# Small per-round operations of a recurrent mixer moved between the steps of its level ladder

## The diff under test

The statistics tile `st` is 48 floats wide instead of 40. In each round the sum `kd[0]+kd[1]` and the product `r*r_k` move ahead of the masks. Their product, the end-state products `bg0` and the copy of a row tile move into the first half-level of the ladder, behind its additions; the low part of the mixed activations and the last product of the own-token term move into the second half-level. On TensorE the product with `blk1` moves from before the ladder into its second half-level, writes `bank[6]` instead of `bank[3]`, and the transposes of `bg0` move there too. ScalarE's copy of the transposes moves along, and its first copy into `U` also waits for `bg0`, which reads the same memory.

```diff
@@ -149,7 +149,7 @@
         csR = sb("csR", [P, 64])
         mixF = sb("mixF", [P, 12, 256])
         modT = sb("modT", [P, 6, KT, 2])
-        st = sb("st", [P, 40])
+        st = sb("st", [P, 48])
         so, sx = st[:, 0:8].rearrange("p (g n) -> p g n", g=2), st[:, 8:12].rearrange("p (g h) -> p g h", g=2)
         o_sum, o_ms, o_rstd, x_sum, x_ms, x_rstd = (st[:, 12 + 2 * n:14 + 2 * n] for n in range(6))
         bank = [ctx.enter_context(nc.psum_tensor(f"bank{i}", [P, NW], F32)) for i in range(8)]
@@ -609,9 +609,11 @@
                             for d in range(2):
                                 if w or not first:
                                     act.wait_ge(lv_U, n + (2 * w + d + 3))
+                                    if first and d == 0:
+                                        act.wait_ge(rw_bg, it + 1)
                                     act.activation(U[:, d], bank[d][:, 0:4 * HALF].rearrange("p (s t) -> p s t", s=4),
                                                    ACT.Copy).then_inc(lv_Us, 1)
-                            if w == 0 and first:
+                            if w == 1 and first:
                                 act.wait_ge(rw_bgT, it + 1)
                                 act.activation(bgt, bank[7][:].rearrange("p (d n j) -> p d n j", d=2, n=2),
                                                ACT.Copy).then_inc(rw_bgs, 1)
@@ -1086,10 +1088,6 @@
                                 e = mm(bank[6][:, n * P + h * RH:n * P + (h + 1) * RH], BF[:, d, 2 * g + h, 0:P],
                                        Vt[:, g, h * RH:(h + 1) * RH], g == 0, True)
                     e.then_inc(rw_R, 1)
-                    pe.wait_ge(rw_bo, it + 1)
-                    mm(bank[3][:, 0:256], blk1, flat(nrm[:])).then_inc(rw_bon, 1)
-
-                    pe.wait_ge(rw_bv, it + 1)
                     settle(pe)
 
                     def levels(n, m, v, first=False):
@@ -1128,6 +1126,9 @@
                                     for k in range(2):
                                         e = pe.transpose(bank[7][:, (2 * d + k) * P:(2 * d + k + 1) * P], bg0[:, d, k], ident)
                                 e.then_inc(rw_bgT, 1)
+                                pe.wait_ge(rw_bo, it + 1)
+                                pe.wait_ge(rw_Rs, it + 1)
+                                mm(bank[6][:, 0:256], blk1, flat(nrm[:])).then_inc(rw_bon, 1)
                             c0 = (0, 1, 2, 3, 4, 6, 8)[2 * v + w]
                             ada_chunks(qa + 4, c0, (0, 1, 2, 3, 4, 6, 8)[2 * v + w + 1], 4)
 
@@ -1151,6 +1152,7 @@
                             pe.wait_ge(rr_v, it * 4 + 3)
                             turn_rows(rows3[:, 0], 5).then_inc(rp_T, 1)
                             pe.wait_ge(rw_S1s, it + 1)
+                            pe.wait_ge(rw_bv, it + 1)
                             settle(pe)
                             for g in range(2):
                                 for h in range(2):
@@ -1630,6 +1632,9 @@
                     for d, mid in ((0, E2[:, 0, 1, 0:1]), (1, E1[:, 1, 1, 128:129])):
                         e = TS(S0s[:, d], bank[3][:, 256 + d * P:256 + (d + 1) * P], mid, None, ALU.mult)
                     e.then_inc(rw_S0s, 1)
+                    R.mark(TT(nrm[:], kd[:, 0], kd[:, 1], ALU.add))
+                    R.mark(TS(ksq[:], r_, dyn(col, f + COL_RK, 1), None, ALU.mult))
+                    R.sync()
 
                     for d in range(2):
                         dve.wait_ge(rw_A, it * 2 + (d + 1))
@@ -1642,20 +1647,22 @@
                                 e = dve.copy_predicated(dst[:, d, h:4:2], mask,
                                                         bank[AB_BANK[d][m][h]][:].rearrange("p (g t) -> p g t", g=2))
                             e.then_inc(done, 1)
-                    part = bass.ds(f * 3, 3)
-                    dve.wait_ge(mix_hi, it + 1)
-                    TT(actL[:, part], mixF[:, part], actH[:, part].bitcast(F32), ALU.subtract)
-                    R.mark(TT(nrm[:], kd[:, 0], kd[:, 1], ALU.add))
-                    R.step(TS(ksq[:], r_, dyn(col, f + COL_RK, 1), None, ALU.mult))
-                    TT(nrm[:], nrm[:], ksq[:], ALU.mult).then_inc(rw_bo, 1)
-                    for d, end in ((0, E1[:, 0, 0, 128:129]), (1, E2[:, 1, 0, 0:1])):
-                        TS(bg0[:, d, 0], be[:, d, 0], end, None, ALU.mult)
-                        e = TS(bg0[:, d, 1], ga[:, d, 0], end, None, ALU.mult)
-                    e.then_inc(rw_bg, 1)
-                    dve.wait_ge(rw_bon, it + 1)
-                    TT(flat(nrm[:]), bank[3][:, 0:256], flat(v_), ALU.mult).then_inc(rw_bv, 1)
-                    tile_done(qa + 2)
-                    dve.tensor_copy(rows3[:, 1], bank[7][:]).then_inc(rr_v, 1)
+                    def end_state():
+
+                        for d, end in ((0, E1[:, 0, 0, 128:129]), (1, E2[:, 1, 0, 0:1])):
+                            TS(bg0[:, d, 0], be[:, d, 0], end, None, ALU.mult)
+                            e = TS(bg0[:, d, 1], ga[:, d, 0], end, None, ALU.mult)
+                        e.then_inc(rw_bg, 1)
+
+                    def bonus():
+
+                        TT(nrm[:], nrm[:], ksq[:], ALU.mult).then_inc(rw_bo, 1)
+
+                    def mixed_low():
+
+                        part = bass.ds(f * 3, 3)
+                        dve.wait_ge(mix_hi, it + 1)
+                        TT(actL[:, part], mixF[:, part], actH[:, part].bitcast(F32), ALU.subtract)
 
                     def levels(n, m, v, first=False):
                         for w in range(2):
@@ -1669,6 +1676,15 @@
                                     dve.wait_ge(lv_XM, m + (2 * w + d - 1))
                                     TT(X[:, d], X[:, d], bank[2 + d][:].rearrange("p (s t) -> p s t", s=4),
                                        ALU.add).then_inc(lv_X, 1)
+                            if w == 0 and first:
+                                end_state()
+                                bonus()
+                                tile_done(qa + 2)
+                                dve.tensor_copy(rows3[:, 1], bank[7][:]).then_inc(rr_v, 1)
+                            if w == 1 and first:
+                                mixed_low()
+                                dve.wait_ge(rw_bon, it + 1)
+                                TT(flat(nrm[:]), bank[6][:, 0:256], flat(v_), ALU.mult).then_inc(rw_bv, 1)
                             if w == 0 and v < 2:
 
                                 dve.wait_ge(rp_T, it * 4 + v + 1)
```

## The computation

```python
def step(S, inp):
    r_t, w_t, k_t, v_t, kk_t, a_t = inp
    sa = jnp.einsum('bhij,bhj->bhi', S, -kk_t)
    S = (S * w_t[:, :, None, :] + sa[..., None] * (kk_t * a_t)[:, :, None, :]
         + v_t[..., None] * k_t[:, :, None, :])
    return S, jnp.einsum('bhij,bhj->bhi', S, r_t)
...
for d in range(2):
    ...
    kd = hs(k * (1.0 + (a - 1.0) * f('rwkv_k_a')))
    yd, Sd = rwkv_scan(rh, hs(decay), kd, vh, kk, hs(a), s0[:, d], reverse=(d == 1))
    ys.append(yd)
    bonuses.append(jnp.sum(rh * kd * r_k, axis=-1, keepdims=True) * vh)
    states.append(Sd)
y = ys[0] + ys[1]
...
out = (yn + (bonuses[0] + bonuses[1]).reshape(b, n, D_RWKV)) * g
```

## The kernel as it stood

| | |
|---|---|
| time, median of 3 | 2980.71 us (2976.76 to 2982.94) |
| profiled execution: time, span | 2983.82 us, 2982.0 us |
| granted TensorE clock, mean | 0.967 |
| TensorE matmul busy | 2812.3 us, 94% |
| VectorE busy | 1619.4 us, 54% |
| ScalarE busy | 1105.5 us, 37% |
| GpSimd busy | 138.5 us, 5% |
| HBM | 201 GB/s over the span |

### Its profile

One profiled execution on the slowest core, in us unless ns is written; L12 is line 12 of the kernel. 1 busy time (PEld: TensorE's weight loads), 2 busy tenths in 40 slices (PEclk: granted clock), 3 DMA queues, 4 the chain that ended last, 5 costly groups with the idle time before them and its releaser, 6 DMA issues. The chain is left out here.

```text
span 2982.0 us, 43393 instructions
## 1 busy us (share of the span) xinstructions
PE 2812.3 (94%) x17443; PEld 2164.0 (73%) x17443; DVE 1619.4 (54%) x2132; ACT 1105.5 (37%) x1493; POOL 138.5 (5%) x201
## 2 busy tenths in 40 slices
PE   6899988899899999999999998888989999999998
PEld 1588655568777777777877786555778888888887
DVE  0466555554655555555565755555455555555555
ACT  0344422224433333333444442222344444444443
POOL 0000011110000000000000002111000000000000
PEclk9999998889999999999999999888999999999999
DMA  9765666656477777777654556666636666666663
GB/s 364 263 187 149 218 225 228 220 176 192 122 233 231 232 231 240 237 231 229 184 167 141 163 159 202 228 227 228 206 121 192 189 190 189 187 190 190 190 187 124
DMA packets 317567, 601.11 MB, mean 202 GB/s; under 512 B 23216, under 2 KB 29320, under 8 KB 317128
## 3 DMA queue, kind: packets, MB, share of 16 engines
q1 hardware_dynamic: 310064, 594.99, 63.0%
q10 hardware_dynamic: 7320, 3.51, 0.5%
HBM read 595.28 MB, written 3.15 MB: 201 GB/s over the span
## 5 line engine op out<-in xcount | busy, mean ns | idle before, releaser
L1757 DVE TENSOR_TENSOR loW<-rawW,hiW 128x1024 fp32r<-128x1024 f32 x484 | 593.1, 1225 | 626.4 <-ACT hiW L667 625.8
L837 PE MATMUL bank<-hiW,actH 128*128 128x512 f32 (+1 forms) x2304 | 900.7, 391 | 2.4 <-DVE loW L1447 2.1
L837 PE MATMUL bank<-hiW,actL 128*128 128x512 f32 (+1 forms) x2304 | 891.5, 387 | 0.0
L837 PE MATMUL bank<-loW,actH 128*128 128x512 f32 (+1 forms) x2304 | 890.8, 387 | 0.0
L667 ACT ACTIVATE hiW<-rawW 128x1024 fp32r<-128x1024 f32 x484 | 513.2, 1060 | 841.9 <-PE bank L837 812.1
L837 PEld LDWEIGHTS bank<-hiW,actH 128*128 128x128 f32 x2304 | 434.0, 188 | 111.4 <-issue 21.1
L837 PEld LDWEIGHTS bank<-hiW,actL 128*128 128x128 f32 x2304 | 433.6, 188 | 88.8
L837 PEld LDWEIGHTS bank<-loW,actH 128*128 128x128 f32 x2304 | 434.0, 188 | 86.3 <-issue 1.0
L837 PE MATMUL bank<-rawW,csR 128*32 128x512 f32 x1536 | 271.7, 645 | 26.6 <-DMA rawW<-in_w_ada 26.1
L837 PE MATMUL bank<-hiW,ffH 128*128 128x512 f32 x640 | 254.5, 398 | 0.0
L837 PE MATMUL bank<-loW,ffH 128*128 128x512 f32 x640 | 252.9, 395 | 0.0
(11 more groups left out here) (272 smaller groups left out, 2379.1 us busy)
## 6 DMA issues: line engine op xcount, KB each, us to landing
rawW<-in_w_ada SPq DMA_DIRECT2D x384, 512.0 KB, 6.2
rawW<-in_w_gate SPq DMA_DIRECT2D x176, 512.0 KB, 3.7
rawW<-in_w_up SPq DMA_DIRECT2D x176, 512.0 KB, 3.8
rawW<-in_w_down SPq DMA_DIRECT2D x176, 512.0 KB, 3.7
rawW<-in_w_in SPq DMA_DIRECT2D x144, 512.0 KB, 3.7
rawW<-in_w_out SPq DMA_DIRECT2D x64, 512.0 KB, 4.3
rawW<-in_w_in SPq DMA_DIRECT2D x16, 160.0 KB, 2.3
x<-in_x_prompt SPq DMA_DIRECT2D x1, 1024.0 KB, 7.2
```

The lines of the kernel that those rows point to most:

```text
L837: return pe.matmul(out, a, b, start=start, stop=stop, skip_group_check=True)
L1757: TT(loW[:, slot], rawW[:, slot], hiW[:, i % LEAD].bitcast(F32), ALU.subtract).then_inc(lo_ready, 1)
```

## On the chip

Faster: a run takes 0.77% less time than it did.

The kernel after takes 2956.07 us (median of 5, 2949.55 to 2964.77) against 2980.71 us (median of 5, 2974.0 to 2985.42): 24.6 us less between the medians. The ratio of the executions is 0.9923, with a 95% interval of 0.9908 to 0.9939, which is 23.0 us.

A forecast was written before the change was run, and what follows sets the result against it. TensorE sets a mixer round's pace, waiting for VectorE's small operations between masks and ladder. 2.75 + 0.6 - 1.35 = 2.0 us a round, 16 us over eight, less one or two: 2966 us, 80% range 2955 to 2977.

The forecast's parts named there:

- The ladder starts at once: Mixer round, between residual products and ladder: TensorE no longer waits for the own-token detour, removing about 2.75 us a round.
- The half-levels: Mixer ladder: the first half-level loses four transposes, about 0.6 us; the second gains them and the own-token product, 1.35 exposed.
- Eight equal rounds: Whole mixer, two layers of four rounds: 2.0 us gained in each makes 16 us, less one or two for waits elsewhere.
- the rival: First two half-levels: waiting U copies and GpSimd sharing time delay both over 2.5 us a round, about 2987 us; slower 0.08.
- The wider tile: Statistics tile: widening it only shifts later tiles; priced at nothing.

## Looking back

### Why the prediction came out right in sum, and where it failed

The change made the kernel 24.6 us faster (2980.71 to 2956.07 us), and 28.1 us when measured again (2980.61 to 2952.47). Forecast were 2966 us: 16 us for the new order of the mixer, less one or two, and nothing for the wider statistics tile. Two causes add up. The new order alone gained 16.8 us, and the wider tile alone 8.7 us, together 25.5. By the ratios with their intervals they gained 18.8 us (14.9 to 22.7) and 10.4 us (6.9 to 13.7), against 23.0 (18.2 to 27.4) and 26.2 (20.6 to 31.9) for both, which agrees within the intervals. So the mechanism of the order was right and its size nearly so, but the sum lacked a second cause. It was luck that the time still fell into the forecast range of 2955 to 2977 us: 2956.07 lies 1 us inside, and the repeated 2952.47 below it.

**The ladder starts at once: right.** The forecast was that 2.75 us go where TensorE waited for VectorE's own-token operations ahead of the ladder. The gap between the residual products (TensorE's last products ahead of the ladder) and the ladder was 2.86 us in the first round and is gone. The two operations that moved ahead of the first mask cost nothing there, as forecast: VectorE still idles 1.60 us before that mask, where it idled 2.24.

**The half-levels: right in sign, each a little too large.** A half-level is one step of the ladder. The first, from which four transposes leave, was to become 0.6 us shorter and went from 3.54 to 3.04 in the first round. The second, which takes them and the own-token product, was to become 1.35 us longer and went from 4.22 to 5.25, so 1.03: the moved own-token product takes 0.60 instead of 0.70, and the three steps overlap at their ends. The sum at full clock is 2.40 us a round (13.07 to 10.67, from the first residual product to the third half-level) instead of 2.0.

**Eight equal rounds: the price came from the one round that was read.** In six of the eight rounds of the kernel before, the clock granted to TensorE was low in the first half-level (0.50), and it took 6.51 us instead of 3.54. There the same stretch took 16.3 to 17.4 us before (17.1 in the mean) and takes 15.0 to 15.1 after. That is 2.1 us a round, near the forecast by chance, since the parts shift: the wait that goes is 2.2 us in the mean, the first half-level becomes 0.96 us shorter, and the second 1.1 us longer in the mean. Eight stretches add up to 17.1 us less with the new order alone (128.9 to 111.8), in two executions that both had full clock in two rounds. What decides which rounds get full clock stays open. The wait ahead of the ladder alone doesn't: in the 5 us before the ladder TensorE was busy for 3.00 us in the first round, which kept the full clock, and for 3.43 in the second, where the clock had already fallen among the residual products (the last four took 0.78 us instead of 0.56). After the change, with that wait gone, seven of eight rounds still met the ladder at low clock. Whether a round has the full clock moves some 4 us (10.7 against 15.0): two profiled executions of the kernel after, 11.0 us apart, differ by 9.9 us in these stretches. The half-level at 0.50 and the same one at 1.00 show two levels of the clock, but no run here shows what in TensorE's work sets them.

**VectorE and GpSimd: the rival did not come.** The strongest way to a slower time was that `U` copies wait for the end-state products, and that GpSimd is slowed. It was priced at over 2.5 us a round. In the first round after, the four end-state products end at 385.56 us, before the second half-level's products begin (385.73), and in all eight rounds ScalarE's first copy into `U` waits for TensorE and not for them. And the two engines met less than before: the two own-token operations on pairs of SBUF tiles took 0.95 and 1.00 us beside GpSimd and take 0.41 each where they are now, and GpSimd's first matrix went from 2.21 to 1.40 us. These are times beside each other's work and apart from it; what the two engines share no run shows.

**The wider tile: priced at nothing, and that was the failed step.** The forecast said that it only shifts later tiles. It does, by 32 bytes a partition, and that is worth 9 to 10 us. The program of the kernel before puts `ffH` and `ffL`, stationary operands of the down projection, at bytes 173152 and 177248 of each partition, that of the kernel after at 173184 and 177280. Matmuls of 512 columns on them that follow each other without a gap took 395 ns each at the first place and 389 at the second (398 and 392 in the group on `hiW` and `ffH`); 1920 of them at 6 ns are 11.5 us, and 192 more on the last block's tiles, which the wide tile moves too, make 1.2. Their busy times fell by 10.7 and 1.2 us, and with the wide tile alone the kernel gained 8.7 us between the medians and 10.4 by the ratio. Moving these two tiles alone, by eight unused floats ahead of them and with every other tile in place, gave 9.7 and 10.1 us, and the two tiles of the same kind that stayed kept their 395 ns. The profile before had shown it, unread: each of the three groups on `ffH` and `ffL` stood 4 to 5 ns above its counterpart on `actH` and `actL`, of the same shape, which start at bytes 32896 and 49280, multiples of 64 (398, 395 and 395 ns against 394, 390 and 390).

What stays open is which property of a place counts. That it is a boundary of 64 bytes was the author's estimate: the two places tried lie 32 bytes apart, the faster one is a multiple of 128 too, and no other offset was tried. Why the matmul rather than the weight load shows it is open as well: the loads' own records are the same, 187 and 188 ns.

### What to carry to other kernels

Where TensorE is busy for 94% of the span, compare the mean time of matmuls of one shape over their stationary tiles: here a group that was slower by one or two per cent (395 against 390 ns) only lay at another offset, and eight floats of padding cured it (389 ns). A harmless-looking change of a tile's width moves every tile that is allocated behind it, so price it, or pad it out, before the rest of a change is judged. And look at more than the first round of a loop: here the first had full clock, and six of eight had not.

### What was not expected of the hardware

- Where the stationary tiles of a matmul lay showed in its time: with `ffH` and `ffL` as in the kernel before, matmuls of 512 columns in long runs without gaps took 395 ns, and with these two alone 32 bytes further 389. The mixer's matmuls, with 64 to 256 columns and in shorter groups, showed nothing: with their tiles moved by 32 bytes and by 64 the kernel took 2952.47 and 2953.52 us.
- One and the same half-level of a round took 3.54 or 6.51 us before, and 3.04 or 5.55 after, by the granted clock; which rounds had which changed from execution to execution of one kernel.
